# Transposes of x and y in the chunk loop moved from TensorE to transposing DMAs, the causal mask moved into the decay product, the y norm's weight moved into w_out

**Profiler page.** The page is one execution under the profiler, slowest core; times in us unless marked ns, Lnnn a source line. Parts: engine busy times, 40 slices in busy tenths (PEclk is TensorE's granted clock), DMA queues, the critical chain, the costliest instruction groups (busy, mean ns, idle before and its releaser), DMA issues.

```text
span 1110.4 us, 21222 instructions; the slowest of 8 cores (1103.4 to 1110.4 us)
## 1 busy us (share of the span) xinstructions
PE 1032.1 (93%) x6728; PEld 536.0 (48%) x6728; DVE 693.5 (62%) x1225; ACT 498.9 (45%) x851; POOL 478.0 (43%) x428
## 2 busy tenths in 40 slices
PE   1389999999999999989999999999999999999993
PEld 1134444444554545534444456555555555554561
DVE  0176956578888888864899664454445444445674
ACT  1175877667777777741433552013101310123454
POOL 2151211057776767754367640444444440012432
PEclk9998999999999999989999999999999999999996
DMA  9995443436555754368872184466565532200113
GB/s 147 243 223 93 126 111 97 112 78 108 110 103 120 143 93 83 78 153 252 224 224 71 20 136 91 99 115 131 118 128 119 123 87 39 39 4 1 77 77 151
DMA packets 94106, 126.23 MB, mean 114 GB/s; under 512 B 9952, under 2 KB 71520, under 8 KB 92336
## 3 DMA queue, kind: packets, MB, share of 16 engines
q0 software_dynamic: 18288, 49.52, 27.3%
q1 hardware_dynamic: 75712, 75.37, 23.6%
HBM read 143.62 MB, written 31.03 MB: 157 GB/s over the span
## 4 chain that ended last, share of the span: by engine, by line
PE 81%; DMA 6%; issue 4%; DVE 4%; ACT 3%; POOL 1%; ACTq 0%; DVEq 0%; SPq 0%; POOLq 0%
PE PS L36 73%; DVE s_W L1097 3%; DMA s_RG<-w_xbc 2%; PE PS L507 2%; PE PS L506 2%; DMA s_YS<-x 2%; DMA s_RG<-w_ada 2%; ACT s_W L720 1%; PE PS L681 1%; PE PS L461 1%; ACT s_U L720 1%; PE PS L458 1%; PE PS L516 1%; DMA s_RG<-w_out 1%; PE PS L523 1%
## 5 line engine op out<-in xcount | busy, mean ns | idle before, releaser
L36 PE MATMUL PS<-s_U,s_RG 128*128 128x512 bf16 (+1 forms) x1424 | 272.7, 338 | 5.8 <-DVE s_U L1094 3.3
L720 ACT ACTIVATE s_W<-PS 128x512 f32<-128x512 f32 (+5 forms) x288 | 165.3, 613 | 168.0 <-PE PS L36 124.1
L1538 POOL TENSOR_TENSOR s_W<-s_W 128x512 bf16<-128x512 f32 (+2 forms) x112 | 164.4, 1486 | 103.5 <-ACT s_W L720 93.0
L36 PE MATMUL PS<-s_YC,s_U 128*128 128x512 bf16 (+3 forms) x911 | 190.9, 346 | 4.0 <-ACT s_W L720 4.0
L1097 DVE SCALAR_TENSOR_TENSOR s_W<-PS,s_mod,s_W 128x512 f32<-128x512 f32 (+3 forms) x192 | 124.9, 659 | 110.2 <-PE PS L36 101.0
L1097 DVE SCALAR_TENSOR_TENSOR s_W<-s_W,s_vecs 128x1024 f32<-128x1024 f32 (+1 forms) x136 | 147.5, 1088 | 51.3 <-ACT s_W L720 42.4
L36 PEld LDWEIGHTS PS<-s_U,s_RG 128*128 128x128 bf16 x1424 | 115.5, 98 | 128.5 <-issue 10.2
L36 PE MATMUL PS<-s_YS,s_U 128*128 128x512 bf16 (+3 forms) x872 | 154.3, 332 | 1.9 <-DVE s_YS L1089 1.9
L720 ACT ACTIVATE s_BC<-PS 128x512 f32<-128x512 f32 (+3 forms) x81 | 41.3, 510 | 228.9 <-PE PS L36 223.7
L36 PE MATMUL PS<-s_YS,s_RG 128*128 128x512 bf16 (+3 forms) x792 | 139.0, 332 | 0.0
L1089 DVE TENSOR_TENSOR s_W<-PS,s_W 128x512 f32<-128x512 f32 (+1 forms) x161 | 103.5, 683 | 41.8 <-PE PS L36 34.9
(11 more groups left out here) (190 smaller groups left out, 1153.9 us busy)
## 6 DMA issues: line engine op xcount, KB each, us to landing
s_RG<-w_ada POOLq DMA_DIRECT2D x24, 512.0 KB, 10.3
s_W<-x SPq DMA_DIRECT2D x5, 2048.0 KB, 13.8
zd<-s_W SPq DMA_DIRECT2D x32, 256.0 KB, 2.3
s_W<-zd SPq DMA_DIRECT2D x32, 256.0 KB, 6.3
s_RG<-w_cv POOLq DMA_DIRECT2D x24, 256.0 KB, 10.3
s_YS<-sts SPq DMA_DIRECT2D x12, 512.0 KB, 6.2
yT<-s_W SPq DMA_DIRECT2D x3, 2048.0 KB, 6.3
s_RG<-sts SPq DMA_DIRECT2D x11, 512.0 KB, 7.6
```

The source lines that it names most:

```text
L36: last = pe.matmul(out, lhsT=l, rhs=m, start=(i == 0), stop=(i == len(pairs) - 1))
L720: A = lambda out, in_, func=AF.Copy, **kw: act.activation(out=out, in_=in_, func=func, **kw)
L1538: return pool.tensor_tensor(out=out, in0=in0, in1=in1, op=op)
```

**Old kernel.**

| what | value |
|---|---|
| time before, median of 3 runs | 1113.38 us (1113.24 to 1113.87) |
| the profiled execution's own time | 1112.03 us |
| its span on the slowest core | 1110.4 us (cores: 1103.4 to 1110.4) |
| TensorE busy | 1032.1 us, 93% |
| VectorE busy | 693.5 us, 62% |
| ScalarE busy | 498.9 us, 45% |
| GpSimd busy | 478.0 us, 43% |
| chain that ended last | TensorE 81%, DMA 6%, VectorE 4%, ScalarE 3% |

**Reference program.**

```python
# Mamba-2 group, chunks of 128 tokens, 16 heads of 64, 2 groups of B and C
acs  = cumsum(dt * a)                                   # per chunk and head
lmat = exp(where(causal, acs[s] - acs[t], -inf))
cb   = einsum('bcsgn,bctgn->bcgst', cm, bm)
y_diag = einsum('bcgest,bctgep->bcsgep', cb * lmat, x * dt)
chunk_states = einsum('bcsgn,bcsgep->bcgepn', bm, x * dt * decay_out)
# scan over chunks: carry * decay + chunk_states ; y_off = cm * exp(acs) @ carry
y = (y_diag + y_off + D * x) * silu(z)
y_ssm = group_rms_norm(y, ssm_norm_w, 2)                # two groups of 512 channels
out = concat(y_conv, y_ssm) @ w_out                     # then LayerNorm, FFN, LayerNorm
```

**Change tried.** x is stored by chunk (`YK`: chunk, then channel block, then token), so that one chunk is 1024 contiguous elements of a partition. One DMA with transpose of 128x1024 bf16, issued by SP, makes `xTb` of a chunk; another puts the normed y back into `YK`. Both sets of TensorE transposes and ScalarE's PSUM copies are gone, and the semaphores follow. The mask is no longer a product of its own: the decay product gets extra rows (`stairs`), whose products sum to a very large negative value where the mask applies and to nothing elsewhere. The norm's factor is applied by ScalarE from `tA` into a doubled `yn`; the norm's weight is multiplied into the y rows of w_out by VectorE (`scale_wo`, eight times, ahead of the use of each block).

```diff
+def stairs():
+    rows = []
+    unit = 1
+    while unit < 128:
+        for b in range(-(-128 // (3 * unit))):
+            a, r = np.zeros(128, np.float32), np.zeros(128, np.float32)
+            seen = set()
+            for i in range(3 * unit * b, min(3 * unit * (b + 1), 128)):
+                digit = (i // unit) % 3
+                seen.add(digit)
+                a[i] = (0.0, -2.0 ** STAIR_LO, -2.0 ** STAIR_HI)[digit]
+                r[i] = (2.0 ** STAIR_HI, 2.0 ** STAIR_LO, 0.0)[digit]
+            if len(seen) > 1:
+                rows.append((a, r))
+        unit *= 3
+    return rows
+NST = len(stairs())
+SEGK = 51 + NST
...
+        YK = YS[:, 0:16384].rearrange("p (c k t) -> p c k t", k=8, t=128)
...
-                pe.matmul(pb[1], lhsT=segL[c % 2][0:51, :], rhs=segR[q // 2][0:51, (q % 2) * 512:(q % 2 + 1) * 512], start=True, stop=False)
-                pe.matmul(pb[1].rearrange("p (h s) -> p h s", s=128), lhsT=identb[:], rhs=bc(maskb[:].unsqueeze(1), [128, 4, 128]), start=False, stop=True).then_inc(p_sg, 1)
+                pe.matmul(pb[1], lhsT=segL[c % 2][0:SEGK, :], rhs=segR[q // 2][0:SEGK, (q % 2) * 512:(q % 2 + 1) * 512], start=True, stop=True).then_inc(p_sg, 1)
...
-            def xT(c):
-                for kx in range(8):
-                    last = pe.transpose(out=pbb[0][:, kx * 128:(kx + 1) * 128], in_=YSv[:, kx, c * 128:(c + 1) * 128], identity=identb[:])
-            def yT(n):
-                for kx in range(8):
-                    last = pe.transpose(out=pbb[0][:, kx * 128:(kx + 1) * 128], in_=yn[:, kx * 128:(kx + 1) * 128], identity=identb[:])
...
 o_main(p, kd):
                 if p == 0:
-                    pe.wait_ge(d_f[3 + kd], 16)
+                    pe.wait_ge(v_wo, kd + 1)
+                if kd == 0:
+                    pe.wait_ge(*yt_in(4 * p + 2))
+                    pe.wait_ge(*yt_in(4 * p + 3))
...
 ScalarE, in a pass:
-                act.wait_ge(p_xT, c + 1)
-                A(xTb[c % 2], pbb[0]).then_inc(a_xt, 1)
+                    a_yn_of(c - 2, 0)
                 a_exp_of(c, 2)
+                    a_yn_of(c - 2, 1)
...
-                    a_ym_of(c - 2)
...
+            def a_yn_of(n, g):
+                act.wait_ge(a_rs, 2 * n + 2)
+                A(yn[n % 2][:, g * 512:(g + 1) * 512], tA[n % 2][:, g * 512:(g + 1) * 512], AF.Identity, scale=small[:, 2 + g:3 + g]).then_inc(a_yn, 1)
...
-            def y_norm(n, g):
-                stt(half(yn, g), half(tA[n % 2], g), small[:, 2 + g:3 + g], half(snw, g), ALU.mult, ALU.mult).then_inc(v_yn, 1)
+            def scale_wo(kd):
+                dve.wait_ge(d_f[3 + kd], 16)
+                y_rows = wo[kd].rearrange("p (k c) -> p k c", c=128)[:, 8:16, :]
+                tt(y_rows, y_rows, bc(vecs[:, V_SNWCH:V_SNWCH + 8].unsqueeze(2), [128, 8, 128]), ALU.mult).then_inc(v_wo, 1)
...
+            scale_wo(0)
             off_part(15, 0)
             conv_out(31)
             off_part(15, 1)
-            y_norm(14, 0)
-            y_norm(14, 1)
+            scale_wo(1)
             y_add(15, 0)
             s_add(15, 0)
+            scale_wo(2)
             y_add(15, 1)
             s_add(15, 1)
+            scale_wo(3)
...
+            def turn_x(c):
+                if c >= 2:
+                    sp.wait_ge(p_y, 2 * c - 2)
+                    sp.wait_ge(v_xw, c - 1)
+                sp.dma_start(out=xTb[c % 2].rearrange("p (k f) -> p k f", f=128), in_=YS[:, c * 1024:(c + 1) * 1024], transpose=True).then_inc(d_xt[c % 2], 16)
+            def turn_y(n):
+                sp.wait_ge(a_yn, 2 * n + 2)
+                sp.dma_start(out=YK[:, n], in_=yn[n % 2], transpose=True).then_inc(d_yt[n % 2], 16)
...
             for c in range(17):
...
                 if c < 15:
                     load_segR(c + 1, 0)
+                if c >= 2:
+                    turn_y(c - 2)
+                if c < 15:
                     load_segR(c + 1, 1)
+                    turn_x(c + 1)
```

More of the change, by code:

```diff
@@ L18 @@
 RMS_EPS = 1e-5
-MASKED = -1e30
+STAIR_LO, STAIR_HI = -12, 63
 V_BADA, V_CW, V_CNW, V_SCW, V_SCB = 0, 48, 72, 80, 128
@@ L24 @@
 NV = 222
-C_ID, C_MLE, C_ONES, C_BONES, C_MASK, C_SEL = 0, 128, 256, 384, 512, 640
-NC_ = 656
+C_ID, C_MLE, C_ONES, C_BONES, C_SEL, C_ML, C_MR = 0, 128, 256, 384, 512, 528, 656
+NC_ = 784
+def stairs():
[16 more added lines that the diff above has]
+SEGK = 51 + NST
 def bc(ap, shape):
@@ L124, in build_program @@
         YSv = YS[:, :].rearrange("p (k t) -> p k t", t=NTOK)
+        YK = YS[:, 0:16384].rearrange("p (c k t) -> p c k t", k=8, t=128)
+        YKs = YS[:, 16384:16512].rearrange("p (k t) -> p k t", t=NS)
         Wb = W.bitcast(BF16)
@@ L144, in build_program @@
         d_wub = [sem(f"d_wub{i}") for i in range(3)]
-        d_vec, u_pl, pre0 = sem("d_vec"), sem("u_pl"), sem("pre0")
+        d_xt = [sem(f"d_xt{i}") for i in range(2)]
+        xt_in = lambda c: (d_xt[c % 2], 16 * (c // 2 + 1))
+        d_yt = [sem(f"d_yt{i}") for i in range(2)]
+        yt_in = lambda n: (d_yt[n % 2], 16 * (n // 2 + 1))
+        d_vec, u_pl = sem("d_vec"), sem("u_pl")
         d_w = [sem(f"d_w{i}") for i in range(5)]
@@ L162, in build_program @@
         v_smp, a_smp, p_smp = sem("v_smp"), sem("a_smp"), sem("p_smp")
[L163 to L168, removed]
+        p_g, p_h, p_b, p_q, p_po, p_cbt, p_ad, p_sg, p_y, p_st = (
+            sem(n) for n in ("p_g", "p_h", "p_b", "p_q", "p_po", "p_cbt", "p_ad", "p_sg", "p_y", "p_st"))
+        a_gcs, a_bt, a_cbs, a_cB, a_exp, a_rsc, a_sqn, a_rs, a_sqc, a_sbf = (
+            sem(n) for n in ("a_gcs", "a_bt", "a_cbs", "a_cB", "a_exp", "a_rsc", "a_sqn", "a_rs", "a_sqc", "a_sbf"))
+        v_tA, v_pf, v_cA, v_mod, v_gb, a_yn, v_out, v_ya, v_sa, v_xw, v_wo = (
+            sem(n) for n in ("v_tA", "v_pf", "v_cA", "v_mod", "v_gb", "a_yn", "v_out", "v_ya", "v_sa", "v_xw", "v_wo"))
         l_g, l_m, l_dec, l_ncp = (sem(n) for n in ("l_g", "l_m", "l_dec", "l_ncp"))
@@ L196, in build_program @@
         csb3 = r3(csb[:, :], 48)
-        cstage = wf(16400, 272)
+        cstage = wf(16400, 144)
         cTf = r3(wf(16912, 136), 17)
@@ L206, in build_program @@
         sqb = [wb(4612 + i * 256, 512) for i in range(2)]
-        xTb = [wb(5124 + i * 512, 1024) for i in range(2)]
-        Sst, Sbf = wf(6148, 1024), wb(7172, 1024)
-        Btok = [wb(7684 + i * 128, 256) for i in range(2)]
+        xTb = [wb(5128 + i * 512, 1024) for i in range(2)]
+        Sst, Sbf = wf(6152, 1024), wb(7176, 1024)
+        Btok = [wb(7688 + i * 128, 256) for i in range(2)]
         segR = [wb(8208 + i * 512, 1024) for i in range(2)]
@@ L216, in build_program @@
         zs = [wf(14352 + i * 512, 512) for i in range(3)]
-        yn = wb(15888, 1024)
-        CBs = [wf(7940, 256), wf(17168, 256)]
-        old3 = lambda p, i: YSf[:, :].rearrange("p (k t) -> p k t", t=NTOK // 2)[:, :, p * 256 + i * 128:p * 256 + i * 128 + 128]
+        yn = [wb(15888, 1024), snw.bitcast(BF16)[:, 0:1024]]
+        CBs = [wf(7944, 256), wf(17168, 256)]
+        old3 = lambda p, i: r3(YSf[:, p * 2048 + i * 1024:p * 2048 + i * 1024 + 1024], 128)
         Sin = [r3(wf(8192 + i * 1024, 1024), 128) for i in range(4)] + [old3(0, 0), old3(0, 1), old3(1, 0), old3(1, 1)]
@@ L382, in pe_program @@
                     pe.wait_ge(v_cs, 12)
-                    pe.wait_ge(c_act, 6)
+                    pe.wait_ge(c_act, 5)
                     pe.wait_ge(v_dt, 2)
@@ L441, in po @@
                 if g == 0:
-                    pe.wait_ge(*((a_sbf, m) if m else (v_zero, 4)))
+                    pe.wait_ge(*((a_sbf, m) if m else (v_zero, 6)))
                     if m:
@@ L453, in y_half @@
                 pe.wait_ge(l_m, 4 * m + 2 * g + 2)
-                pe.wait_ge(a_xt, m + 1)
+                pe.wait_ge(*xt_in(m))
                 M = Mh[(2 * m + g) % 3]
@@ L457, in y_half @@
                     k = 4 * g + kx
-                    pe.matmul(pb[3][:, kx * 128:(kx + 1) * 128], lhsT=YSv[:, k, tm:tm + 128], rhs=diagD[:, k, :], start=True, stop=False)
+                    pe.matmul(pb[3][:, kx * 128:(kx + 1) * 128], lhsT=YK[:, m, k, :], rhs=diagD[:, k, :], start=True, stop=False)
                     for i in range(2):
@@ L476, in cbt @@
                     pe.wait_ge(pre_ok, 24)
-                elif c < 3:
-                    pe.wait_ge(a_xt, c)
-                else:
-                    pe.wait_ge(a_ym, c - 2)
+                else:
+                    pe.wait_ge(a_bt, c)
+                    pe.wait_ge(a_cbs, c)
+                    pe.wait_ge(v_mod, c)
                 for g in range(2):
@@ L502, in seg @@
                     if c == 0:
[L503 removed]
+                        pe.wait_ge(d_segc, 128)
                 if q % 2 == 0:
                     pe.wait_ge(d_sR[q // 2], 16 * (c + 1))
[L506 to L524 removed]
+                pe.matmul(pb[1], lhsT=segL[c % 2][0:SEGK, :], rhs=segR[q // 2][0:SEGK, (q % 2) * 512:(q % 2 + 1) * 512], start=True, stop=True).then_inc(p_sg, 1)
             pe.wait_ge(silu, 8)
@@ L565, in o_main @@
```

(74 more changed lines are left out.)

28 lines of the change are left out of this document (1 added, 27 removed).

**Estimate beforehand.** The prediction took TensorE as the loop's bound, busy for all 258 us. Saving 29 us in the loop and giving back 9 us behind it made -20 us: 1094 us, range 1082 to 1122.

**Effect.** New time over old: 1.0112, so slower.

| what | before | after |
|---|---|---|
| time, median | 1113.53 us | 1126.62 us |
| ratio of the times | | 1.0112 (95% interval 1.0092 to 1.0132): slower by 1.1% |
| span of the profiled execution, slowest core | 1110.4 us | 1123.3 us |
| start of the first to start of the last decay product ("the loop"), median of the 8 cores | 265.2 us | 260.2 us |
| core 3: first decay product at | 215.2 us | 211.6 us |

On core 3, the slowest of before: -3.6 us ahead of the loop, -4.6 in it, +17.7 behind it, together +9.5 us. The part ahead of the loop scatters from core to core; in the median of the 8 cores it is 212.7 us before and 213.1 after, and the part behind the last decay product grew from 629.1 to 647.8 us.

The account below looks back on a forecast made before the run.

Parts of the forecast that it names:

- What leaves TensorE: In each of 16 loop passes, four mask products and sixteen transposes leave TensorE: 1.8 us a pass, 29 us in all.
- The mask's term: In each loop pass, four mask products go, each moving TensorE's next start by 0.23 us: 0.92 us a pass.
- No other engine takes over: In the loop, VectorE (213 us, less two norm products per pass) and ScalarE (191) stay below a pass of about 15 us.
- The cost behind the loop: Behind the loop, first output products wait for VectorE's eight scalings of w_out's y rows: 9 us given back.
- the first scaling: Behind the loop, VectorE's first scaling of w_out, an operation like one of 1.22 us, costs 4 to 5 us, partly hidden.
- The next three: Behind the loop, the second, third and fourth scalings of w_out cost 1 to 3 us each.
- The 3.6 us wait for w_out: Behind the loop, TensorE's existing 3.6 us wait for w_out hides part of the first scaling's cost.
- The clock fell as feared: Behind the loop, some lowered clock follows the waits for the scalings; no separate size, within the 9 us.
- The strongest way to the other side: In the loop, transposing DMAs of 10 us or more queue up: pass 20 us, not 16.9; about 1165 us; slower overall 0.22.

**Why the prediction was wrong.**

The prediction was 1094 us, faster with 0.73; the kernel took 1126.6 us, slower by 1.1%, outside the range of 1082 to 1122.

**The main cause.** The change gave the loop 5 us instead of the 29 forecast, since VectorE and GpSimd then waited for each other, and it lost 17 us behind the loop, since the output products wait for VectorE's scalings of w_out. With the scalings left out the kernel took 1109.6 us, 17.0 less; with GpSimd's gates and decays cut to an eighth as well it took 1096.5 us.

**What leaves TensorE: right in kind, too small.** The prediction put 1.8 us per pass, 29 us in all, on four mask products and sixteen transposes. With GpSimd's gates and decays cut to an eighth and w_out not scaled, the loop took 235.6 us on the best cores against 265.2 before, 29.6 less. That this is the predicted number is luck: TensorE was still idle for 6.7 of the 235.6 us, so its stream had become some 36 us shorter (265.2 against 228.9). The mask's term was mis-sized. The prediction counted the 0.23 us from the mask product's start to the next; with the mask merged, the stretch around a decay product became 0.43 us shorter (2.37 to 1.94 us), as the decay product with 51 rows had also held up the products around it by 0.2 us. Why it did is not known.

**"No other engine takes over": this step failed.** It took VectorE's 213 of 258 us, less the norm products, as time that would fit a pass of 15 us. Busy time was added up per engine as if each worked alone. But in these traces VectorE's operations with two SBUF inputs do not run side by side with GpSimd's: an x product (VectorE, 128x1024, both inputs in SBUF) that started 0.27 us ahead of GpSimd's decay took 1.22 us, and one that started 0.03 us behind it took 5.39, ending 1.08 us after GpSimd's run of three operations. Before the change 86 of 120 x products in the loop started with no GpSimd operation running and each took 1.22 us; after it all 120 started while one ran, and 39 of them took 5.4 us or more. Operations of VectorE that read one input from PSUM stayed at 680 ns in all kernels. The Trainium skill, "SBUF — State Buffer", section "SBUF: two separate sides", calls it "an **exclusive lock**, not a bandwidth split": VectorE with two SBUF inputs against a GpSimd operation that reads SBUF, and who starts first keeps it for the whole instruction. The traces agree that the order of the two starts decides between the 1.22 and the 5.39 us above; they differ in how long the later one waits, as the 5.39 us lasted through three GpSimd instructions and not one.

In the changed kernel the x product took 3.5 us on average instead of 1.4, and VectorE was busy for 231 of 258 us with less to do. That the kernel before was free of most of this was a matter of phase: with only the mask's products removed from it, a pure saving for TensorE, it became slower, 1120.8 against 1111.9 us, VectorE was busy for 232 of 240 us, and every x product started while GpSimd ran. Making GpSimd's decay wait for the x product, which was meant to remove the collision, brought that product back to 1.25 us but lengthened the taps of the short convolution from 1.03 to 1.33 us, and the time was still 1123.1 us.

**The cost behind the loop: right in kind, half in size.** The prediction said 9 us. On one core it is 17.7 us, and the run without the scalings gives 17.0. The term that was mis-sized is mainly the first scaling: put at 1.2 us of work and 4 to 5 us of wait, it took 6.36 us next to GpSimd's decay and gates, and TensorE waited 10.85 us. The next three cost 2.97, 3.35 and 3.35 us where 1 to 3 each was said. The 3.6 us wait for w_out was hidden as forecast. The clock fell as feared: after the 10.85 us of idle time five products took 2.29 us, at the lower of the two levels (1.2 GHz), where later ones take 1.24. But the kernel before had the same 2.29 us behind its 3.58 us of idle time; over 470 to 520 us the granted clock was 0.93 before and 0.80 after, on the same core.

**The strongest way to the other side: not it.** It was that a transposing DMA takes 10 us or more, so that SP's queue sets the pass and the time becomes about 1165 us. Transposes of y did land 13.4 us after issue (the median of one half of them, 7.6 of the other), those of x after 7.5 us. But with plain copies in their place, which landed in about 7 us, the time was 1128.0 us and the loop 260.4. They have slack. In the changed kernel TensorE's waits for the small loads of the decay product's rows, which stand in the same queue, were at most 1.7 us on a core; where the loop was made shorter, they came to 15 us on the worst cores.

What stays open: in which measure the hold and the length of GpSimd's own chain share the last 13 us of gain, since cutting GpSimd's work shortens both; and why the first scaling, which started 0.9 us ahead of the decay, did not get in first. GpSimd was issuing five loads just then, but these alone do not hold VectorE: an x product of the same core that started during the same five issues, at 476.32 us, took its 1.22 us.

**What to carry to other kernels.**

Before work is taken off the bounding engine, check VectorE's operations with two SBUF inputs and GpSimd's operations as one resource: add their times, look at which pairs lie close together in time, and expect them to collide once the pass changes length. Here the sum alone would have warned and not decided. By their times where nothing holds them, a pass of the changed kernel has 9.5 us of GpSimd's operations (six of about 1.27 us and a decay of 1.89) and 4.2 us of VectorE's (four taps of 0.75 us and an x product of 1.22), an estimate of 13.7 us for a pass that was to take 15. A fix of one such pair by order can move the collision to the next. A step folded into the weights still has a place in some engine's order: look for a place where no consumer waits for it, not right ahead of the first use (no run here tried another place).

**What the runs showed of the hardware.**

- A VectorE operation of 128x1024 bf16 with two SBUF inputs took 1.22 us by itself and 5.39 us when it started 0.03 us behind the first of three GpSimd operations without a gap, and ended 1.08 us behind the last; GpSimd's decay took 1.89 us when it was first and 2.71 when VectorE was.
- While GpSimd only issued DMAs, such an operation took its 1.22 us (start at 476.32 us, core 3 of the changed kernel).
- Transposing DMAs of 128x1024 bf16 from SBUF to SBUF took 7.5 us (x) and 13.4 and 7.6 us (y, the two buffers) to landing in the median, plain copies of the same size in their place about 7 us.
- A product of 512 columns over 116 rows took 0.38 us and one over 51 rows 0.39, so the mask rode along for nothing; the next product started 0.32 us behind the one with 51 rows and 0.21 behind the one with 116.
- Removing 64 of TensorE's products made a kernel 0.9% slower (1120.8 against 1111.9 us), with the granted clock at 1.00 in the loop.
